# Prompt attention: scores by 32-query column groups, and probabilities turned by VectorE

### What does this kernel compute?

```python
def chunk_causal_attention(q, k, v, q_pos, k_pos):
    scale = (D_NOPE + D_ROPE) ** -0.5          # 64 + 32
    k_chunk = k_pos // CHUNK                   # CHUNK = 64
    def block(args):                           # 128 queries
        qb, pb = args
        s = jnp.einsum('bqhd,bkhd->bhqk', qb, k, preferred_element_type=F32) * scale
        mask = k_chunk[None, :] <= (pb // CHUNK)[:, None]
        p = jax.nn.softmax(jnp.where(mask[None, None], s, -jnp.inf), axis=-1)
        return jnp.einsum('bhqk,bkhd->bqhd', p.astype(v.dtype), v)
...
    o_b = chunk_causal_attention(q_b, k_b, kv[..., D_NOPE:], pos, k_pos)
    o_b = o_b.reshape(B, T, W_B) * jax.nn.silu(z_b)
```

### What was edited?

Queries of a head are taken in four groups of 32. For each group, four matmuls with 32 stationary columns write four column groups: the i-th gets every 128-key tile's i-th block of 32 keys. So a PSUM tile has partition (i, query) and column (tile, key). A head has one "part" of four query groups up to tile 8, and two parts of two groups beyond. The maxima of the four partition blocks are brought together by GpSimd (three small copies), reduced by VectorE, and spread by GpSimd (three copies). VectorE's 32x32 transpose puts the probabilities straight into the layout that the products want; TensorE's transposes, their PSUM banks and both copies out of them are gone. The hidden keys are masked by a 97th row of queries and keys, which GpSimd fills. Sums over the four blocks are a small matmul per tile against a folded identity. All engines walk one list of parts: VectorE takes the maxima of part s+2, the transpose of part s, then the minimum of part s+2; the products of a pair follow three and four parts later. All small work shares one PSUM bank, one use per head.

```diff
+            for half in kT:
+                hidden = half[HQ:HQ + 1, :, :].rearrange("p h (t c) -> p h t c", c=P)
+                pool.memset(hidden[:, :, :, 0:CH], 0.0)
+                pool.memset(hidden[:, :, :, CH:P], UNSEEN)
...
+    PAIRS, PARTS, B, SLOTS, HELD = HB // 2, 4, 32, 3, 4
...
-        sps = ps(f"{tag}_sps", [P, 5, 512])
-        tps = [ps(f"{tag}_t0"), ps(f"{tag}_t1")]
-        ops = ps(f"{tag}_o")
+        sps = ps(f"{tag}_sps", [P, 2 * SLOTS, 512])
+        aux, ops = ps(f"{tag}_aux"), ps(f"{tag}_o")
...
+                self.kt = m + 1
+                self.n = B * self.kt
+                self.wide = 128 if self.kt <= 4 else 256 if self.kt <= 8 else 512
+                self.own = 4 if self.kt <= 8 else 2
+                self.parts = PARTS // self.own
...
+            for s, (z, h, part) in enumerate(parts_in_order):        # GpSimd
...
+                pool.wait_ge(part_r, s + 1)
+                for i in range(1, 4):
+                    u = pool.tensor_copy(low[0:B, s % HELD, i, 0:z.own], low[i * B:(i + 1) * B, s % HELD, 0, 0:z.own])
+                u.then_inc(gathered, 1)
+                pool.wait_ge(low_r, s + 1)
+                for i in range(1, 4):
+                    u = pool.tensor_copy(top[i * B:(i + 1) * B, s % HELD, 0:z.own], top[0:B, s % HELD, 0:z.own])
+                u.then_inc(top_r, 1)
...
-                    pe.matmul(flat[:, z.at(h) + lo:z.at(h) + hi], qT[0:HQ, z.m % 2, h, :], kT[h // 4][0:HQ, h % 4, lo:hi],
-                              start=True, stop=True).then_inc(sc_r, 1)
...
-                for i in range(4 * b, min(4 * b + 4, z.kt)):
-                    mm = pe.transpose(tps[p][:, i % 4 * P:(i % 4 + 1) * P], Pr[:, slot(z, 2 * j + p), i * P:(i + 1) * P], ident[:, :])
-                mm.then_inc((tr_a, tr_b)[p], 1)
...
+                since(pe, exp_r, z.slot(h, part) - SLOTS + 1)
+                to = z.scores_of(h, part)
+                for u in range(z.own):
+                    at = (part * z.own + u) * B
+                    for i in range(4):
+                        mm = pe.matmul(to[i * B:(i + 1) * B, u, :].rearrange("p (t c) -> p t c", c=B), qT[0:HQ + 1, z.m % 2, h, at:at + B],
+                                       keys[:, :, i * B:(i + 1) * B], start=True, stop=True)
+                mm.then_inc(sc_r, 1)
...
+            for s in range(len(parts_in_order) + 4):                 # TensorE
+                if s in begins:
+                    between(*begins[s])
+                if s < len(parts_in_order):
+                    scores(*parts_in_order[s])
+                for n, back in enumerate((3, 4)):
+                    if s - back in turned_by:
+                        products(*turned_by[s - back], n, 2)
...
-                act.copy(PT[:, z.turned(j, b) % 2, 0, 0:w], tps[0][:, 0:w]).then_inc(pt_a, 1)
...
+                for u in range(z.own):                               # ScalarE
+                    at = part * z.own + u
+                    a = act.activation(Pr[:, n % 2, at, 0:z.n], of[:, u, :], ACT.Exp, bias=top[:, s % HELD, u:u + 1],
+                                       accum_out=ls[:, z.m % 2, at, h:h + 1])
...
-                dve.tensor_copy(PT[:, z.turned(j, b) % 2, 1, 0:w], tps[1][:, 0:w]).then_inc(pt_b, 1)
...
+                dve.tensor_reduce(low[:, s % HELD, 0, 0:z.own], z.scores_of(h, part), AX, ALU.max, negate=True).then_inc(part_r, 1)
...
+                dve.tensor_reduce(top[0:B, s % HELD, 0:z.own], low[0:B, s % HELD, :, 0:z.own].rearrange("p i u -> p u i"), AX, ALU.min).then_inc(low_r, 1)
...
+                u = dve.transpose(to[:, own], Pr[:, n % 2, own, 0:z.n].rearrange("p u (t k) -> p u t k", k=B))
...
+                if following:                                        # VectorE
+                    maxima(*following)
...
+                turned(z, h, part)
+                if following:
+                    lowest(*following)
```

More of the change, by code:

```diff
@@ L52 @@
 RING = 5
+UNSEEN = -1.0e30
 AHEAD = 6
@@ L1375, in attention @@
     tiles = list(range(NT))
-    PAIRS = HB // 2
+    PAIRS, PARTS, B, SLOTS, HELD = HB // 2, 4, 32, 3, 4
     with ExitStack() as ctx:
@@ L1386, in attention @@
         qT = sb(f"{tag}_qT", [P, 2, HB, P])
[L1387 to L1391, removed]
+        Pr = sb(f"{tag}_P", [P, 2, PARTS, 512])
+        PT = sb(f"{tag}_PT", [P, 4, NT, P])
+        low = sb(f"{tag}_low", [P, HELD, PARTS, PARTS])
+        top = sb(f"{tag}_top", [P, HELD, PARTS])
+        ls = sb(f"{tag}_ls", [P, 2, PARTS, HB])
+        fold, rc = sb(f"{tag}_fold", [P, B]), sb(f"{tag}_rc", [P, HB])
         G = sb(f"{tag}_G", [P, HB * DV])
@@ L1394, in attention @@
         obT = sb(f"{tag}_obT", [P, 2, 512])
-        sps = ps(f"{tag}_sps", [P, 5, 512])
-        tps = [ps(f"{tag}_t0"), ps(f"{tag}_t1")]
-        ops = ps(f"{tag}_o")
+        sps = ps(f"{tag}_sps", [P, 2 * SLOTS, 512])
+        aux, ops = ps(f"{tag}_aux"), ps(f"{tag}_o")
         q_in, z_in, stored = ([sem(n + "0"), sem(n + "1")] for n in ("q_in", "z_in", "st"))
[L1399 to L1403, removed]
+        cqt, cqt_out, qps, qb_out, rot, roped, qbt, qT_out, ones = (
+            sem(n) for n in ("cqt", "cqt_out", "qps", "qb_out", "rot", "roped", "qbt", "qT_out", "ones"))
+        sc_r, part_r, gathered, low_r, top_r, exp_r, pt_r, pv_r, oU_r, seen = (
+            sem(n) for n in ("scores", "part", "gathered", "low", "top", "exp", "pt", "pv", "oU", "seen"))
+        folded, inv, g_r, gT, obT_r, init = (sem(n) for n in ("folded", "inv", "gate", "gateT", "obT", "init"))
         block = ctx.enter_context(nc.Block())
@@ L1406, in attention, with __init__ @@
         flat = sps[:, :, :].rearrange("p a b -> p (a b)")
-        spare = sps[:, 4, :]
         class Size:
-            def __init__(self, t, m, prev):
+            def __init__(self, m, prev):
                 self.m = m
[L1414 to L1436, removed]
@@ L1438, in attention @@
-        sizes = []
-        for m, t in enumerate(tiles):
-            sizes.append(Size(t, m, sizes[-1] if sizes else None))
-        after = lambda z: sizes[z.m + 1] if z.m + 1 < len(sizes) else None
[L1443 to L1450, removed]
+                self.kt = m + 1
+                self.n = B * self.kt
@@ new lines, in __init__, with slot, exps, at @@
+                self.wide = 128 if self.kt <= 4 else 256 if self.kt <= 8 else 512
+                self.own = 4 if self.kt <= 8 else 2
+                self.parts = PARTS // self.own
+                self.s0 = prev.s0 + HB * prev.parts if prev else 0
+            def slot(self, h, part):
+                return self.s0 + h * self.parts + part
+            def exps(self, h):
+                return self.slot(h, self.parts - 1) + 1
+            def at(self, h, part):
+                return self.slot(h, part) % SLOTS * 1024
@@ new lines, in scores_of @@
+            def scores_of(self, h, part):
+                at = self.at(h, part)
+                return flat[:, at:at + self.own * self.wide].rearrange("p (u k) -> p u k", u=self.own)[:, :, 0:self.n]
+        sizes = []
+        for m in tiles:
+            sizes.append(Size(m, sizes[-1] if sizes else None))
+        heads_in_order = [(z, h) for z in sizes for h in range(HB)]
+        parts_in_order = [(z, h, part) for z, h in heads_in_order for part in range(z.parts)]
+        begins = {z.slot(h, 0): (z.m, h) for z, h in heads_in_order}
@@ L1452, in _ @@
+        turned_by = {z.slot(2 * j + 1, z.parts - 1): (z, j) for z in sizes for j in range(PAIRS)}
+        after = lambda z: sizes[z.m + 1] if z.m + 1 < len(sizes) else None
+        no = lambda z, h: z.m * HB + h
         @block.sync
@@ L1466, in _ @@
             load_z(0)
-            if len(tiles) > 1:
-                load_q(1)
+            load_q(1)
             for z in sizes:
@@ L1483, in _ @@
             store(len(tiles) - 1)
-            for p in range(min(2, len(tiles))):
+            for p in range(2):
                 sp.wait_ge(stored[p], (len(tiles) + 1 - p) // 2 * 16)
@@ L1488, in _, with unmask @@
         def _(pool):
-            for p in range(4):
-                u = pool.memset(Pr[0:CH, p, 0:NT * P].rearrange("p (t c) -> p t c", c=P)[:, :, CH:P], 0.0)
-            u.then_inc(zero, 1)
+            pool.memset(qT[HQ:HQ + 1, :, :, 0:CH], 1.0)
+            pool.memset(qT[HQ:HQ + 1, :, :, CH:P], 0.0).then_inc(ones, 1)
+            def unmask(m, half):
+                pool.wait_ge(sc_r, sizes[m].exps(4 * half + 3))
+                pool.memset(kT[half][HQ:HQ + 1, :, m * P + CH:(m + 1) * P], 0.0).then_inc(seen, 1)
+            for s, (z, h, part) in enumerate(parts_in_order):
+                if part == 0 and h == 4 and after(z):
+                    unmask(z.m, 0)
+                if part == 0 and h == 0 and z.m:
+                    unmask(z.m - 1, 1)
+                pool.wait_ge(part_r, s + 1)
[6 more added lines that the diff above has]
+                u.then_inc(top_r, 1)
         @block.tensor
         def _(pe):
-            pe.wait_ge(wu_in, 3 * 16)
```

(287 more changed lines are left out.)

21 lines of the change are left out of this document (removed).

### What does the profiler show before the change?

How to read it: one execution, slowest core, us unless ns; L and a number is a source line. 1 busy time by engine, 2 the same in 40 slices (tenths; PEclk the granted TensorE clock), 3 DMA queues, 4 the chain that set the end, 5 groups by cost and what they waited for, 6 DMA issues and landing times. The chain is left out here.

```text
span 3850.9 us, 64024 instructions
## 1 busy us (share of the span) xinstructions
PE 3632.5 (94%) x25552; PEld 2574.5 (67%) x25552; DVE 1711.8 (44%) x4404; ACT 1261.8 (33%) x3117; POOL 167.8 (4%) x193
## 2 busy tenths in 40 slices
PE   6999999978997979999999998999999999799998
PEld 3777777757886535666665445767767776677775
DVE  1443343445663235655554222122122112599996
ACT  1111111125663226655553011122122212355553
POOL 0000000011111000000000000000000000000100
PEclk8999999989998989999999999999999999899999
DMA  7111111143311020000003563111111111434333
GB/s 293 47 54 47 60 46 46 44 105 105 97 49 47 3 61 32 25 17 17 14 9 122 203 229 110 71 71 54 65 71 65 56 70 65 181 115 165 140 131 118
DMA packets 123795, 319.68 MB, mean 83 GB/s; under 512 B 39016, under 2 KB 57368, under 8 KB 118360
## 3 DMA queue, kind: packets, MB, share of 16 engines
q1 hardware_dynamic: 120840, 290.58, 20.9%
q0 software_dynamic: 2768, 26.47, 2.4%
HBM read 207.26 MB, written 109.74 MB: 82 GB/s over the span
## 5 line engine op out<-in xcount | busy, mean ns | idle before, releaser
L2378 PE MATMUL e_p<-e_hT,w_ahead 128*128 128x128 f32 x3264 | 411.1, 276 | 3.5 <-DMA shared<-w_in_o 3.5
L2378 PEld LDWEIGHTS e_p<-e_hT,w_ahead 128*128 128x128 f32 x3264 | 389.7, 193 | 11.5 <-issue 11.5
L535 PEld LDWEIGHTS a_p<-a_hT,w_even 128*128 128x128 f32 x3264 | 368.6, 193 | 9.4 <-issue 7.7
L535 PE MATMUL a_p<-a_hT,w_even 128*128 128x128 f32 x3264 | 368.8, 276 | 1.3 <-DVE a_hT L318 1.3
L550 PE MATMUL a_p<-w_even,a_hT 128*128 128x512 f32 (+2 forms) x1024 | 369.5, 521 | 0.0
L550 PEld LDWEIGHTS a_p<-w_even,a_hT 128*128 128x128 f32 x1024 | 193.7, 190 | 164.3 <-issue 115.2
L1701 DVE TENSOR_REDUCE q_mx<-q_sps 128x1 f32<-128x512 f32 (+4 forms) x320 | 181.5, 583 | 215.6 <-PE q_sps L1542 214.7
L2770 PE MATMUL h_b<-h_w,h_oT 128*128 128x512 f32 x512 | 236.6, 596 | 0.0
L2225 PE MATMUL c_b<-shared,c_oc 128*128 128x512 f32 x512 | 225.8, 601 | 10.8 <-DMA c_oc<-scr_ob 10.8
L2329 ACT ACTIVATE e_r<-e_p 128x512 f32<-128x512 f32 x66 | 39.4, 597 | 518.7 <-PE e_p L2384 299.0
L1630 ACT ACTIVATE q_P<-q_sps,q_mx 128x512 f32<-128x512 f32 (+4 forms) x320 | 190.6, 602 | 20.3 <-DVE q_mx L1706 15.5
(11 more groups left out here) (461 smaller groups left out, 5770.5 us busy)
## 6 DMA issues: line engine op xcount, KB each, us to landing
scr_qkg<-e_r SPq DMA_DIRECT2D x68, 512.0 KB, 2.6
h_rq<-scr_qkg SPq DMA_DIRECT2D x17, 2048.0 KB, 10.5
scr_iz<-e_r SPq DMA_DIRECT2D x34, 512.0 KB, 2.6
scr_qkv<-a_cv SPq DMA_DIRECT2D x17, 768.0 KB, 3.2
d_sc<-scr_qkv SPq DMA_DIRECT2D x17, 768.0 KB, 4.6
wa<-w_ada SPq DMA_DIRECT2D x8, 1536.0 KB, 16.4
w_ahead<-w_ada POOLq DMA_DIRECT2D x8, 1536.0 KB, 7.9
w_ahead<-w_in_o POOLq DMA_DIRECT2D x6, 2048.0 KB, 10.2
```

What stands on the lines that cost most here:

```text
L535: mm = pe.matmul(bank[g][:, (c % 4) * P:(c % 4 + 1) * P], w[:, k, c * P:(c + 1) * P], hT[:, p, k, :], start=k == 0, stop=k == KD - 1)
L2378: mm = pe.matmul(bank[n % 4][:, c * P:(c + 1) * P], w[k][:, a:a + P], hT[:, p, k, :], start=k == 0, stop=k == KD - 1)
```

### How long did it take before?

| | before |
|---|---|
| median of 3 runs | 3856.28 us (3854.42 to 3856.79) |
| the profiled execution | 3852.64 us |
| its span in the profile | 3850.9 us |
| TensorE busy | 3632.5 us, 94% |
| VectorE busy | 1711.8 us, 44% |
| ScalarE busy | 1261.8 us, 33% |
| GpSimd busy | 167.8 us, 4% |
| mean granted TensorE clock | 0.975 |
| first and last scores of prompt attention start at | 1441.0 us, 2072.4 us |

### What happened to the run time?

Faster: a run takes 2.2% less time than it did.

The changed kernel takes 3772.16 us (median of 4 runs, 3764.37 to 3778.13) against 3856.53 us for the kernel before on the same chip: a ratio of 0.9779, 95% interval 0.976 to 0.9799. It is 84 us faster.

What follows compares the result with a forecast made beforehand. TensorE was taken to bound the stage: 74 + 10 - 156.5 gives about -72 us, of which some 40 us come back through close engines and hand-offs, leaving about -30. Forecast 3826 us, between 3775 and 3905.

Steps and rivals of the forecast that it cites:

- Faster, because TensorE bounds the stage and loses its transposes: Attention stage: TensorE, busy 103.9 of 106 us in the last stretch, sets the time; faster by over 0.2% given 0.62.
- Four column groups run together at the old price per column: Scores: four records with 32 stationary columns each overlap, so the time per column stays at 0.94 ns.
- The way to the other side: Scores: four groups give only twice one's rate, doubling scores from tile 5, about 4040 us; slower by over 0.2% given 0.31.
- a floor of about 70 ns under the price of every scores record: Scores up to tile 8: 32 records cost 2.2 us a head, 143 us for 64 heads against 69 by columns, adding 74.
- The transposes at 156.5 us: TensorE: the 1088 removed transposes were taken to free 156.5 us.
- the prediction's balance for TensorE: TensorE's net change: 74 for scores plus 10 for folded sums less 156.5 for transposes, about -72 us.
- The folded sums: TensorE: the new sums over the four blocks add some 10 us.
- VectorE close to TensorE: Last tile: VectorE needs 5.4 us a head for maxima, transpose and minimum, against 6.1 on TensorE.
- the hand-offs through GpSimd giving back 40 us: Between TensorE and VectorE, so close in time, GpSimd's hand-offs should give back some 40 us of the gain.
- The first tiles would wait longer: First tiles, where TensorE already idles 5 of 31 us: waits grow; no separate size given.

### Why was the prediction half right?

The main cause of the 84 us: in the prompt's attention TensorE was the engine that set the pace, and the change took its 1088 transposes, and the waits for the copies out of their banks, off it, while the scores cost it about the same as before (275.8 us against 273.7). With the transposes put back into the changed kernel, read by nobody, it took 3888.1 us, 116 us more, and 31 us more than the kernel before. The transposes had to go together with the copies: leaving 768 of them out of the kernel before gave only 20 us of the 82 or so that they take on TensorE (107 ns each), since TensorE then waited for the copies; copies cut to 8 columns alone gave 26 us; both gave 61.

- Faster, because TensorE bounds the stage and loses its transposes: right in direction. The prediction read TensorE's 98% busy time in the last tiles as the one limit. In the kernel before the copies' round lay close under it, which neither busy share nor the 27.6 us of TensorE's idle time in the stage showed. The change also removes that round, so the miss did no harm here.
- Four column groups run together at the old price per column: right. A record of 512 columns costs 116 ns where one for all 128 queries cost 481, a factor of 4.1. The Trainium skill, "TensorEngine Tiling (Array Packing)", section "Theoretical Speedup", gives up to 4 for a small dimension of 32 or less; this trace agrees within the tails that busy time counts twice. The way to the other side, twice the rate only, did not come.
- **The step that failed: a floor of about 70 ns under the price of every scores record, which made the scores up to tile 8 cost 143 us, 74 more than by their columns.** Measured there: 79.6 us, 11 more than the 69. A record of 32 columns cost 16 ns and one of 256 columns 60. The 70 ns came from the products, 151.6 us over 2176 records of 128 columns, where the price per column gave 120 ns. But their weight loads follow each other at 54 ns, half of a transpose's 107: two groups of 64 columns side by side at the full rate each, and the rest of the 70 ns is tails that overlap other work. There was no floor in that row.
- The transposes at 156.5 us: too high. At 107 ns each they are 116 us; the rest of the group's busy time overlaps other groups. The two errors of size, 63 us too dear for the scores and 40 us too much for the transposes, pull opposite ways and partly cancel, which is luck: the prediction's balance for TensorE was -72 us, and its busy time in the stage fell by 104 us (628.0 to 523.9). The folded sums, taken at 10 us, came to 3.8.
- VectorE close to TensorE, the hand-offs through GpSimd giving back 40 us: the parts were priced well (1.21 us for the maxima and 1.23 us for the transpose of 1024 columns, 0.12 for the minimum), the consequence was too large. TensorE's idle time in the stage rose from 27.6 to 49.7 us, by 22. With each of GpSimd's small copies made twice, 0.7 us more for a part, the kernel took 15 us more. So -104 + 22 = -82 us stands where the prediction had -72 + 40, about -30.
- The first tiles would wait longer: right in kind. The first seven tiles gained 1.4 us although TensorE has 10 us less to do there. The loss lies in the second and third tiles, which took 48.3 us against 38.3; the others gained. With GpSimd's copies made twice the seven tiles together moved by 0.5 us, so the hand-offs' length is not what holds them. The clock has a part in it, see the end; what the rest is was not separated.

### What carries over to other kernels?

When an engine is 98% busy, look for the round right under it before pricing what leaves it: an engine that waits on a copy of every result gives back little of the work that is taken from it, unless the copy goes too. Price short records by the distance of their weight loads within a run, not by busy time over count, and do not take a floor from records of which the width already explains the time. Matmuls with 32 stationary columns that neighbour each other in different column groups cost a quarter each here (116 ns against 481), and are a way to get a layout that VectorE's 32x32 transpose finishes.

### What did the hardware show unexpectedly?

- In the changed kernel a column group gets two records in a row before the next group has its turn. With the two loops of a part's scores exchanged, four in a row cost no more (512 columns: 15.0 us against 14.9 for 128 records), eight in a row cost 2.4 times (256 columns: 18.4 us against 7.7).
- The granted clock came up later in the small tiles of the changed kernel. The second and third tiles, before and then after (stretch and its length; busy us and instructions of TensorE, its weight loads, VectorE, ScalarE and GpSimd; granted clock, as a share of full speed; DMA share; GB/s):

```profile
1462.50:1480.70 18.20, 15.60 (x96) 10.02 (x95) 10.79 (x37) 12.23 (x46) 0.00 (x0) 1.00 0.13 42
1480.70:1500.80 20.10, 18.43 (x115) 11.39 (x115) 11.87 (x36) 13.56 (x46) 0.00 (x0) 1.00 0.12 39
```

```profile
1463.70:1489.00 25.30, 21.33 (x323) 12.87 (x327) 9.99 (x32) 12.69 (x74) 9.85 (x52) 0.70 0.10 32
1489.00:1512.00 23.00, 20.30 (x335) 13.42 (x335) 11.36 (x30) 13.59 (x73) 9.11 (x48) 0.84 0.10 35
```

  In these two tiles the clock was at its upper level of 2.4 GHz throughout before, with TensorE 86 and 92% busy, and for part of the time at 1.2 GHz after, with TensorE 84 and 88% busy. The two took 48.3 us against 38.3. The changed kernel with the loops of its scores exchanged had more work for TensorE in the second tile, and there the clock was at the upper level throughout and the tile 3 us shorter than in the changed kernel:

```profile
1464.41:1486.65 22.24, 20.36 (x321) 15.48 (x320) 10.33 (x32) 12.69 (x74) 9.80 (x52) 1.00 0.11 36
```

  So some 3 us of the 7 lost in the second tile go with the clock, an estimate from that one run, which was not made to test this; how the rest of the 10 us divides between the clock and the new order's waits was not tried.
